# Weight tiles stored with pitches of 132 and 129 elements instead of 128, in a four-layer hybrid transformer

### What does this kernel compute?

```python
z = h @ w_in[l]                                              # first two layers
x = x + mix @ w_out[l]
x = x + jnp.square(jax.nn.relu(h @ w_mlp_in[l])) @ w_mlp_out[l]
...
proj = h @ w_in                                              # last two layers
branch = jnp.einsum('bsnc,ncd->bsnd', ys, w_branch)
x = x + mixed @ w_out
h2 = rms_norm_2(x, norm_ff)
return x + jnp.square(jax.nn.relu(h2 @ w_ff1)) @ w_ff2
```

### What does the change do?

The buffers of high and low halves get longer rows: tile j of a unit begins at element 132 j in the buffer of high halves and at 129 j in that of low halves, instead of at 128 j in both. The raw buffer stays as it is. The copy and the subtraction write eight blocks of 128 elements with a gap behind each, and the matmuls name the weight tile at its new place. One unit's buffer begins 1056 elements (high) or 1032 elements (low) behind the last one's. Numbers and order of all instructions stay the same.

```diff
--- before.py
+++ after.py
@@ -31,6 +31,8 @@
 HD = 64
 EPS = 1e-6
 UNIT = 1024
+HI_PITCH = 132
+LO_PITCH = 129
 WB = 3
 FF = 4 * D
 CONV_NORM = 11
@@ -136,8 +138,8 @@
         hL = sb("hL", [P, NK, T], F32R)
         rstd = sb("rstd", [P, T])
         w_raw = sb("w_raw", [P, 2, UNIT])
-        w_hi = sb("w_hi", [P, WB, UNIT], F32R)
-        w_lo = sb("w_lo", [P, WB, UNIT], F32R)
+        w_hi = sb("w_hi", [P, WB, NK * HI_PITCH], F32R)
+        w_lo = sb("w_lo", [P, WB, NK * LO_PITCH], F32R)
         C = sb("C", [P, len(CONSTS), P])
         ident, ones, pair_ones, rot1, rot2, neg_tri, neg_ones = (C[:, i, :] for i in range(7))
         later_one = C[:, 10, :]
@@ -220,17 +222,31 @@
         SIGMOID = "sigmoid_and_others"
         GELU = "gelu_apprx_tanh_and_others"
 
+        def parts(x, pitch):
+
+            return x.rearrange("p (j c) -> p j c", c=pitch)[:, :, 0:P]
+
+        def hi_of(u, j=None):
+
+            return parts(w_hi[:, u % WB, :], HI_PITCH) if j is None else w_hi[:, u % WB, j * HI_PITCH:j * HI_PITCH + P]
+
+        def lo_of(u, j=None):
+
+            return parts(w_lo[:, u % WB, :], LO_PITCH) if j is None else w_lo[:, u % WB, j * LO_PITCH:j * LO_PITCH + P]
+
+        def raw_of(u):
+
+            return parts(w_raw[:, u % 2, :], P)
+
         def split_hi(u):
 
             if u >= len(UNITS):
                 return
-            _, _, _, nk, ntile, _ = UNITS[u]
-            w = nk * ntile * P
             act.wait_ge(w_loaded[u % 2], 16 * (u // 2 + 1))
             if u >= WB:
                 n = UNITS[u - WB][5] + UNITS[u - WB][4] - 1
                 act.wait_ge(acc_ready[n % 2], n // 2 + 1)
-            act.activation(w_hi[:, u % WB, 0:w], w_raw[:, u % 2, 0:w], ACT.Copy).then_inc(hi_split, 1)
+            act.activation(hi_of(u), raw_of(u), ACT.Copy).then_inc(hi_split, 1)
 
         def by_dve(u):
 
@@ -243,10 +259,8 @@
             eng.wait_ge(lo_split_dve if mine else lo_split, sum(by_dve(x) == mine for x in range(u + 1)))
 
         def split_lo_dve(u):
-            _, _, _, nk, ntile, _ = UNITS[u]
-            w = nk * ntile * P
             dve.wait_ge(hi_split, u + 1)
-            dve.tensor_tensor(w_lo[:, u % WB, 0:w], w_raw[:, u % 2, 0:w], w_hi[:, u % WB, 0:w], ALU.subtract)\
+            dve.tensor_tensor(lo_of(u), raw_of(u), hi_of(u), ALU.subtract)\
                 .then_inc(lo_split_dve, 1)
 
         def load_unit(u):
@@ -272,12 +286,11 @@
                     load_vec(layer + 1)
 
         def split_lo(layer):
-            for u, (of, _, _, nk, ntile, _) in enumerate(UNITS):
+            for u, (of, *_) in enumerate(UNITS):
                 if of != layer or by_dve(u):
                     continue
-                w = nk * ntile * P
                 pool.wait_ge(hi_split, u + 1)
-                pool.tensor_tensor(w_lo[:, u % WB, 0:w], w_raw[:, u % 2, 0:w], w_hi[:, u % WB, 0:w], ALU.subtract)\
+                pool.tensor_tensor(lo_of(u), raw_of(u), hi_of(u), ALU.subtract)\
                     .then_inc(lo_split, 1)
 
         class Group:
@@ -303,8 +316,7 @@
                         pe.wait_ge(acc_free[n % 2], n // 2)
                 for j, k in enumerate(ks):
                     ready(k)
-                    c = k * ntile * P + t * P
-                    wh, wl = w_hi[:, u % WB, c:c + P], w_lo[:, u % WB, c:c + P]
+                    wh, wl = hi_of(u, k * ntile + t), lo_of(u, k * ntile + t)
                     pe.matmul(acc[n % 2][:, :], wh, H[:, k, :], start=(opens and j == 0), stop=False)
                     pe.matmul(acc[n % 2][:, :], wl, H[:, k, :], start=False, stop=False)
                     last = pe.matmul(acc[n % 2][:, :], wh, Lo[:, k, :], start=False, stop=(closes and j == len(ks) - 1))
```

### What did one profiled run look like?

How to read it: one execution, slowest core, us unless ns; L and a number is a source line. 1 busy time by engine, 2 the same in 40 slices (tenths; PEclk the granted TensorE clock), 3 DMA queues, 4 the chain that set the end, 5 groups by cost and what they waited for, 6 DMA issues and landing times.

```text
span 3772.8 us, 44713 instructions
## 1 busy us (share of the span) xinstructions
PE 3647.3 (97%) x17876; PEld 2805.4 (74%) x17876; DVE 2131.7 (57%) x3000; ACT 1336.3 (35%) x2282; POOL 1195.8 (32%) x486
## 2 busy tenths in 40 slices
PE   8989999998999999999999999999999999999998
PEld 6646888865688878577777678887767777778887
DVE  7887565788655564633363585456553255365444
ACT  6354121534521132545333432122344433342212
POOL 0003444200244443132323244444213232334443
PEclk9989999998999999999999999999999999999999
DMA  4101333220133342021222133234112221223332
GB/s 139 40 12 62 97 99 95 90 63 12 45 95 95 97 140 81 29 79 56 78 62 73 56 91 99 95 95 148 46 45 73 62 79 62 65 73 94 99 95 84
DMA packets 80798, 292.39 MB, mean 77 GB/s; under 512 B 9648, under 2 KB 11088, under 8 KB 80080
## 3 DMA queue, kind: packets, MB, share of 16 engines
q1 hardware_dynamic: 77808, 278.49, 23.5%
q10 hardware_dynamic: 2784, 11.03, 0.9%
HBM read 285.30 MB, written 2.10 MB: 76 GB/s over the span
## 4 chain that ended last, share of the span: by engine, by line
PE 86%; DVE 9%; issue 2%; ACT 2%; DMA 0%; SPq 0%; DVEq 0%; ACTq 0%
PE acc L336 24%; PE acc L338 23%; PE acc L337 23%; PE banks L607 2%; PE banks L656 2%; PE banks L977 2%; PE banks L639 2%; PE banks L994 1%; PE banks L1731 1%; DVE stat L743 1%; DVE QK L892 1%; DVE conv_c L1396 1%; DVE near L920 1%; DVE pair L408 1%; PE banks L614 1%
## 5 line engine op out<-in xcount | busy, mean ns | idle before, releaser
L280 POOL TENSOR_TENSOR w_lo<-w_raw,w_hi 128x1024 fp32r<-128x1024 f32 x482 | 1195.6, 2481 | 2549.9 <-ACT w_hi L233 2549.9
L233 ACT ACTIVATE w_hi<-w_raw 128x1024 fp32r<-128x1024 f32 x518 | 549.0, 1060 | 1717.3 <-PE acc L338 1638.1
L336 PE MATMUL acc<-hH,w_hi 128*128 128x512 f32 x1776 | 729.7, 411 | 11.8 <-DVE sig L2119 6.6
L338 PE MATMUL acc<-hL,w_hi 128*128 128x512 f32 x1776 | 698.6, 393 | 0.0
L337 PE MATMUL acc<-hH,w_lo 128*128 128x512 f32 x1776 | 697.8, 393 | 0.0
L336 PEld LDWEIGHTS acc<-hH,w_hi 128*128 128x128 f32 x1776 | 337.3, 190 | 97.8 <-issue 25.7
L336 PE MATMUL acc<-H,w_hi 128*128 128x512 f32 x1024 | 400.5, 391 | 3.8 <-DVE L L400 3.8
L336 PE MATMUL acc<-midH,w_hi 128*128 128x512 f32 x1024 | 401.0, 392 | 0.3
L371 DVE TENSOR_TENSOR xT<-acc,xT 128x512 f32<-128x512 f32 x160 | 110.6, 692 | 511.3 <-PE acc L338 498.9
L337 PE MATMUL acc<-midH,w_lo 128*128 128x512 f32 x1024 | 398.7, 389 | 0.0
L338 PE MATMUL acc<-midL,w_hi 128*128 128x512 f32 x1024 | 398.6, 389 | 0.0
(11 more groups left out here) (338 smaller groups left out, 4720.3 us busy)
## 6 DMA issues: line engine op xcount, KB each, us to landing
w_raw<-in_stream SPq DMA_DIRECT2D x518, 512.0 KB, 3.6
cw<-in_cmpw ACTq DMA_DIRECT2D x2, 2048.0 KB, 7.5
mixed<-in_cmpw ACTq DMA_DIRECT2D x2, 2048.0 KB, 12.9
x_tok<-in_x SPq DMA_DIRECT2D x2, 1024.0 KB, 7.6
out<-probsT SPq DMA_DIRECT2D x4, 512.0 KB, 4.0
stack<-Z ACTq DMA_DIRECT2D x8, 128.0 KB, 2.3
stack<-Z ACTq DMA_DIRECT2D x8, 127.8 KB, 2.4
masks_f<-in_masks SPq DMA_DIRECT2D x1, 960.0 KB, 12.1
```

What stands on the lines that cost most here:

```text
L233: act.activation(w_hi[:, u % WB, 0:w], w_raw[:, u % 2, 0:w], ACT.Copy).then_inc(hi_split, 1)
L280: pool.tensor_tensor(w_lo[:, u % WB, 0:w], w_raw[:, u % 2, 0:w], w_hi[:, u % WB, 0:w], ALU.subtract)\
L336: pe.matmul(acc[n % 2][:, :], wh, H[:, k, :], start=(k == 0), stop=False)
L338: last = pe.matmul(acc[n % 2][:, :], wh, Lo[:, k, :], start=False, stop=(k == nk - 1))
```

### How fast was the old version?

| | |
|---|---|
| time, median of 2 runs | 3773.99 us (3772.89 to 3775.09) |
| span of the profiled execution | 3772.8 us |
| TensorE matmul busy | 3647.3 us, 97% |
| TensorE weight loads busy | 2805.4 us, 74% |
| VectorE busy | 2131.7 us, 57% |
| ScalarE busy | 1336.3 us, 35% |
| GpSimd busy | 1195.8 us, 32% |
| mean granted TensorE clock | 0.980 |

### What did the forecast say?

The prediction took TensorE's stream of split weight matmuls to bound the kernel. Its terms, all off the path, summed to 0 us against 3772.8 us before; it forecast 3768 us, range 3670 to 3795 us.

### Did it help?

Run time went up by 1.6%.

The kernel with the longer pitches takes 3833.51 us (3831.85 to 3835.16) against 3773.99 us before: 59.5 us more, ratio 1.0155 with a 95% interval of 1.0138 to 1.0172. It is slower by about 1.5%, and the interval lies clear of 1.

A forecast was written before the change was run, and what follows sets the result against it.

The forecast's parts named there:

- The stream of split matmuls bounds the kernel: TensorE's split weight matmuls, lines L336 to L338, hold 70% of the chain of waits, at 226.7 ns a matmul.
- Copy, subtraction and their gaps are off the path: ScalarE's copy (1060 ns) and GpSimd's subtraction (2481 ns) may grow by half and still end within a 5440 ns unit.
- 37 ns to spare: On TensorE, a weight load of 190 ns lies under the matmul before it, with this margin before setting the step.
- the slow case: Low-half loads from 4-byte starts grow from 190 to 250 ns, giving 3862 us; chance of slower by over 2%: 0.11.
- The 13.3 ns of each step: Part of TensorE's 226.7 ns step beyond 213.3 ns for 512 columns, put down to changing weights or colliding reads.
- a fixed price of changing weights: Likeliest reading of the 13.3 ns: independent of offset, since steps are even; 3768 us, chance of within 2% 0.67.
- the sum of what must change: Net effect claimed on the path: 0 us, as copy, subtraction and weight loads were all held to be off it.
- the gain is up to 155 us: If the 13.3 ns went from all 11,650 steps: 3619 us; partial gain 3660 to 3740 us; chance of over 2% 0.22.
- a conflict that comes each time: Rival reading of the 13.3 ns: a collision at every step, not ruled out because all offsets were multiples of 512 bytes.
- its bad case: The present 226.7 ns steps, read as already holding the conflict, so that new offsets could only remove up to 13.3 ns.
- A kernel within 2%: Outcome for the whole kernel held likeliest, chance 0.67, on the ground of a fixed price of changing weights.

### Why was the prediction wrong?

**The cause.** The time from one split matmul's start to the next (the step; a split matmul is one of the three fp32r products that make up an fp32 one) depends on the distance in SBUF, modulo 256 bytes, between the weight tiles and the activations that TensorE multiplies with them. Before, all these distances were multiples of 256 bytes and the step was 226.7 ns in the MLPs' stream. With pitches of 132 and 129 elements only 2 of the 48 tile places (3 buffers, 8 tiles, high and low) keep such a distance, the step is 232.7 ns on average instead of 227.3 ns, and the kernel takes 3833.51 us instead of 3773.99. The proof needs no pitch at all: with tiles of 128 elements as before and both weight buffers moved by 64 bytes against the activations the kernel took 3839.03 us, with everything moved by 64 bytes, activations too, 3775.14 us. The same weight addresses, two times. In keeping with it, within the kernel with the longer pitch on the low halves alone the same weight tiles take median steps up to 12 ns apart beside two sets of activations that lie 128 bytes apart modulo 256.

One line each of those two runs and of the changed kernel shows it. First the kernel with only the weights moved, a stretch of 40 us in an MLP (busy us of each engine, granted clock, DMA share, GB/s):

```profile
3600.00:3640.00 40.00, 40.00 (x173) 32.03 (x172) 9.30 (x11) 8.10 (x8) 16.80 (x7) 1.00 0.32 100
```

Then the kernel with everything moved:

```profile
3600.00:3640.00 40.00, 39.98 (x176) 32.77 (x175) 28.87 (x26) 8.50 (x8) 17.59 (x8) 1.00 0.31 102
```

The clock is 1.00 and TensorE busy to the end in both, with 173 and 176 matmuls. VectorE does more in the second (26 instructions against 11), at another point of the MLP, and that is not what TensorE is slowed by: in MLP steps during which VectorE, ScalarE and GpSimd all rest, the first kernel takes 233.1 ns on average and the second 226.95 ns. GpSimd's subtractions in the changed kernel, one per unit of 24 matmuls (start, us), give the same in another way:

```profile
3620.66 2.42 POOL L293 TENSOR_TENSOR w_lo<-w_raw,w_hi 128x1024 fp32r<-128x1024 f32 x1 [3.19 <-ACT w_hi L249]
3626.27 2.40 POOL L293 TENSOR_TENSOR w_lo<-w_raw,w_hi 128x1024 fp32r<-128x1024 f32 x1 [3.19 <-ACT w_hi L249]
3631.83 2.41 POOL L293 TENSOR_TENSOR w_lo<-w_raw,w_hi 128x1024 fp32r<-128x1024 f32 x1 [3.17 <-ACT w_hi L249]
3637.42 2.42 POOL L293 TENSOR_TENSOR w_lo<-w_raw,w_hi 128x1024 fp32r<-128x1024 f32 x1 [3.19 <-ACT w_hi L249]
```

Three units, one in each buffer, take 16.76 us, 232.8 ns a matmul, and GpSimd is not what they wait for: it rests 3.2 us in each.

Point by point:

- **The stream of split matmuls bounds the kernel: right.** It holds 70% of the chain of waits before and after.
- **Copy, subtraction and their gaps are off the path: right.** 1063 and 2491 ns against 1060 and 2481 ns, each with us of rest in a unit of 5.6 us.
- **A weight load has 37 ns to spare under its matmul, and the slow case is a load of low halves grown to 250 ns: wrong as the way to a slower kernel.** The load is 190 ns in the changed kernel too, and the step grew all the same. With the longer pitch on the high halves alone, all starts at multiples of 16 bytes, the kernel already took 3832.89 us. The spans of loads and matmuls side by side do not show what they do to one another.
- **The 13.3 ns of each step beyond the 512 columns look like a fixed price of changing weights, so the sum of what must change is 0 us: wrong, and this step cost the prediction.** On average 5.4 ns a matmul came on top. The claim rested on steps being even over all tiles and slices. They were even because every tile lay at a good distance. Evenness over places that are alike in the one thing that is changed is no evidence on that thing.
- **If the offset matters, the gain is up to 155 us: wrong in sign.** The prediction named a conflict that comes each time as the other reading, but took the present steps for its bad case. They were the good one: no run had a mean step below 227.3 ns, and every change of distance off the 256 bytes cost 44 to 65 us.
- **The forecast of 3768 us with a range of 3670 to 3795 us: missed, 38.5 us above the range.** A kernel within 2% was held likeliest and came out, but not for the reason given: that the change cost under 2% was luck. The forecast also lay 6 us under the 3774 us that a sum of 0 us gives, for which no reason was stated.

The Trainium skill's page "SBUF — State Buffer", section "Who interferes with whom", lists two read ports for TensorE, one for moving data and one for weight loads, and calls them independent. In these runs the time is not independent of how the two operands lie to one another: the same loads and the same matmuls take 226.7 or 233.3 ns a step, by the distance between weights and activations, and the measurement decides. Which part of the reading makes the difference is not shown. The Trainium skill's page "TensorE: Matmul & The Clock Gate", section "Back-to-back issue gap", gives 518 cycles for an isolated matmul of 512 columns at the high clock, which is about 216 ns as an estimate; no kernel here came down to that, as the best stream held 226.7 ns and no split matmul of any run followed the one before it by less than 224 ns.

What stays open is how the chip makes 226.7 ns at one distance and up to 254 ns at another. That the two reads of TensorE meet in parts of SBUF that repeat every 256 bytes is a guess: no run shows those parts, and with only the low halves moved by 64 bytes the step that grew most (235.5 ns) is not the one in which the low halves are loaded (229.3 ns) but the one after it. With both weight buffers moved by 64 bytes all distances are alike, and still steps of 231 and of 236 ns alternate, and a place in the buffers that takes 231 ns in one pass takes 236 ns in another, so something besides the addresses has a part in the single step. With the longer pitch on one half alone two of the 72 places in the MLPs (3 buffers, 8 tiles, 3 products) even had a median step of 224 ns, so whether some distance is better than a multiple of 256 bytes is not settled. Of uniform distances only 0, 64, 128 and 256 bytes (and 320 and 384, which come with them in the last layers) were run, and a longer pitch that is itself a multiple of 256 bytes was not tried.

### What carries over to other kernels?

Where TensorE streams fp32r matmuls of 512 columns with a new weight tile each, as here, keep the distance from every weight tile to the activations it meets at a multiple of 256 bytes: pitches, and also sizes of tiles that lie between the two, since rounding those to 128 bytes can undo it. When such a stream slows down at an unchanged clock and with no wait, compare the distance between starts of matmuls, place by place in the buffers, before blaming the engines that write them. And before an even step is called a fixed price, ask whether anything in the trace ever varied what the change will vary.

### What did the runs show of the hardware?

- The distance from start to start of fp32r matmuls of 512 columns with 128-column weight loads at the high clock: 226.7 ns with distances that are multiples of 256 bytes, on average 233.3 ns with 64 and 232.7 ns with 128 bytes, and single places from 224 to 254 ns with mixed distances.
- With all distances at 64 bytes most steps alternate between 231 and 236 ns, and one place in the buffers takes either in different passes; the average stays at 233.3 ns.
- It makes no difference where the pair lies as a whole: moved by 32 and by 64 bytes the kernel took 3775.45 and 3775.14 us.
- A bad distance on one weight tile of three matmuls is more than a third of the loss. With the low halves alone moved by 64 bytes the kernel lost 44 us, with both halves 65 us, and the steps that begin with the two products of high halves grew as well, to 229.3 and 228.5 ns.
- Neither the recorded length of the loads (190 ns) nor the share in which TensorE is busy shows any of this.
